# Rotary tables, gains and validity spread by TensorE from a few rows, and own tokens of x kept by a copy on the chip

## The edit

The rotary tables are cut to what differs. The row half of the angles is the same for 64 tokens on end, so its 2 x 4 rows of 64 values for each of cos and sin are read into partitions 0 and 64, with the two gain rows and the validity row; TensorE multiplies them by a row of ones, which spreads them over 64 partitions each in three banks, and ScalarE copies the banks into cos, sin, qk_gain and valid. The column half repeats in every block, and is read once (128 x 64 for each table) and copied over the four blocks by GpSimd. These small reads and those of the bias parts are issued by ScalarE at the start. TensorE does the spreading and the bias product ahead of the first transpose of x. ScalarE copies the own tokens out of each block of x into h before that block is squared in place, and the second read of x is gone.

```diff
@@ -103,6 +103,10 @@
 PAIRS = NT // 2
 
 B_Q, B_T, B_KV = (0, 1), (2, 3), 4
+B_ANGLES, B_GAINS, B_VALID = 1, 4, 5
+ANGLES_W = 2 * TT * HD // 2
+GAINS_W = 2 * HD
+ROWS_W = ANGLES_W + GAINS_W + BAND
 B_OUT, B_TR, B_UP, B_DOWN, B_PLE, B_NORM = (1, 3), (4, 5), (6, 7), (0, 1), (2, 3), 2
 KBT_BANK = (7, 4)
 S_BANK = (0, 1, 2, 3, 5, 6, 7, 4)
...
@@ -161,7 +165,9 @@
         probs = sb("probs", [P, NA, SEQ], f32, at=at)
         pt = [sb(f"pt{r}", [P, TT, 2, P], f32, at=at) for r in range(2)]
         raw_last = sb("raw_last", [P, len(LAST), D], f32, at=at2)
-        assert at == at2 == place
+        rope_col = sb("rope_col", [P, 2, HD // 2], f32, at=at3)
+        wide_rows = sb("wide_rows", [P, ROWS_W], f32, at=at3)
+        assert at == at2 == place and at3[0] <= place[0]
 
 
         at = list(place)
...
@@ -236,8 +242,8 @@
         slot_in = [sem(f"slot_in{s}") for s in range(SLOTS)]
         first_x_in, first_w_in = ([sem(f"first_{a}_in")] for a in "xw")
         last_in = [sem(f"last_in{b}") for b in range(CB)]
-        consts_in = {n: sem(f"{n}_in") for n in ("ident", "attn_g", "rope", "qk_g", "sinks", "bias_parts", "valid", "p", "later_g",
-                                                 "h", "final_g", "ple_g")}
+        consts_in = {n: sem(f"{n}_in") for n in ("ident", "attn_g", "rope_col", "wide_rows", "sinks", "bias_parts", "p", "later_g",
+                                                 "final_g", "ple_g")}
         ones_ready, gain_mm, gain_wide = sem("ones_ready"), sem("gain_mm"), sem("gain_wide")
         zeros_ready, fold_ready, power_ready, turn_ready = sem("zeros_ready"), sem("fold_ready"), sem("power_ready"), sem("turn_ready")
         tr_done, x_hi_done, xt_done, x_lo_done = sem("tr_done"), sem("x_hi_done"), sem("xt_done"), sem("x_lo_done")
...
@@ -245,7 +251,8 @@
         x_squared, x_summed, x_mean, x_normed = sem("x_squared"), sem("x_summed"), sem("x_mean"), sem("x_normed")
         bias_mm, bias_sum, bias_out, bias_in, bias_ready = (sem("bias_mm"), sem("bias_sum"), sem("bias_out"), sem("bias_in"),
                                                             sem("bias_ready"))
-        tables_ready = sem("tables_ready")
+        rows_mm, rows_wide, cols_wide, tables_ready, x_kept = (sem("rows_mm"), sem("rows_wide"), sem("cols_wide"), sem("tables_ready"),
+                                                               sem("x_kept"))
         h_squared, norm_mm, norm_mean, norm_ready = sem("h_squared"), sem("norm_mm"), sem("norm_mean"), sem("norm_ready")
         va_done, ka_done, ka_squared, ka_mean, ka_normed = (sem("va_done"), sem("ka_done"), sem("ka_squared"), sem("ka_mean"),
                                                             sem("ka_normed"))
...
@@ -307,20 +314,13 @@
             def load(u):
                 if BEFORE[u] is not None:
                     kind, n = BEFORE[u]
+                    if kind == "x":
+                        sp.wait_ge(x_kept, n + 1)
                     sp.wait_ge(*((x_squared, TT * (n + 1)) if kind == "x" else (pv_done, PAIRS // 2) if kind == "pv" else used(n)))
                 sp.dma_start(raw_of(u), weights[u]).then_inc(slot_in[SLOT[u]], 16)
 
             def load_x(b):
                 sp.dma_start(raw[:, b, :].rearrange("p (t c) -> p t c", t=TT), x_v[:, :, cols(b)]).then_inc(slot_in[b], 16)
-
-            def load_folded(dst, src, done):
-                for s in range(2):
-                    sp.dma_start(dst[rows(s), :], src[:, s * FOLD:(s + 1) * FOLD]).then_inc(consts_in[done], 16)
-
-            def load_bias_parts():
-                sp.dma_start(table[:, :], rel_bias_table).then_inc(consts_in["bias_parts"], 16)
-                sp.dma_start(onehot[:, :], c_onehot).then_inc(consts_in["bias_parts"], 16)
-                sp.dma_start(mask_row[:, :], c_mask.to_broadcast([HEADS, PITCH])).then_inc(consts_in["bias_parts"], 16)
 
             def store_bias():
                 sp.wait_ge(bias_sum, 1)
...
@@ -339,29 +339,22 @@
             sp.dma_start(raw[:, 0, :].rearrange("p (t c) -> p t c", t=TT), x_v[:, :, cols(0)]).then_inc(first_x_in[0], 16)
             sp.dma_start(raw_of(0), weights[0]).then_inc(first_w_in[0], 16)
             load_x(1)
-            load_bias_parts()
             late = min(u for u in range(U_OUT, UNITS) if BEFORE[u] and BEFORE[u][0] == "u" and BEFORE[u][1] >= ATTENTION_DONE)
             for u in range(1, UNITS - 1):
                 load(u)
                 if u in (5, 10):
                     load_x(u // 5 + 1)
+                if u == 2:
+                    for i, angles in enumerate((c_cos, c_sin)):
+                        by_column = bass.AP(tensor=angles.tensor, offset=HD // 2, ap=[[0, 2], [HD, P // 2], [1, HD // 2]])
+                        sp.dma_start(rope_col[:, i, :], by_column).then_inc(consts_in["rope_col"], 16)
                 if u == 7:
                     store_bias()
-                if u == 16:
-                    sp.dma_start(cos[:, :, :], c_cos.rearrange("(t p) c -> p t c", p=P)).then_inc(consts_in["rope"], 16)
-                if u == 17:
-                    sp.dma_start(sin[:, :, :], c_sin.rearrange("(t p) c -> p t c", p=P)).then_inc(consts_in["rope"], 16)
-                if u == 18:
-                    sp.dma_start(qk_gain[:, 0, :], q_norm_g.to_broadcast([P, HD])).then_inc(consts_in["qk_g"], 16)
-                    sp.dma_start(qk_gain[:, 1, :], k_norm_g.to_broadcast([P, HD])).then_inc(consts_in["qk_g"], 16)
                 if u == U_OUT - 1:
                     load_bias()
 
                     logits = bass.AP(tensor=sink_logits.tensor, offset=0, ap=[[0, TOK], [1, 2], [1, HEADS - 1]])
                     sp.dma_start(sink[:, :], logits).then_inc(consts_in["sinks"], 16)
-                    sp.dma_start(valid[:, :], c_valid.to_broadcast([P, BAND])).then_inc(consts_in["valid"], 16)
-                if u == U_OUT + 6:
-                    load_folded(h, x[OWN0:OWN0 + TOK, :], "h")
                 if u == U_OUT + 7:
                     sp.dma_start(p_tok[:, :], p).then_inc(consts_in["p"], 16)
                     sp.dma_start(norm_g[:, 1, :], mlp_norm_g).then_inc(consts_in["later_g"], 16)
...
@@ -387,8 +380,11 @@
             def halves(t):
                 return t.rearrange("p (a x c) -> p a x c", a=2, x=2)
 
-            pool.wait_ge(consts_in["qk_g"], 32)
-            pool.wait_ge(consts_in["rope"], 32)
+            pool.wait_ge(consts_in["rope_col"], 32)
+            for i, angles in enumerate((cos, sin)):
+                pool.tensor_copy(angles[:, :, HD // 2:], rope_col[:, i, :].unsqueeze(1).to_broadcast([P, TT, HD // 2])).then_inc(cols_wide, 1)
+            pool.wait_ge(cols_wide, 2)
+            pool.wait_ge(rows_wide, 3)
             t_own = OWN0 // P
             pool.tensor_tensor(q_cos[:, :], cos[0:TOK, t_own, :], qk_gain[0:TOK, 0, :], ALU.mult).then_inc(tables_ready, 1)
             for i in range(2):
...
@@ -417,7 +413,7 @@
             pool.wait_ge(q_mean, 1)
             pool.tensor_tensor(q_rstd[:, :], q_ms[:, :], half_power[0:TOK, 0:HEADS], ALU.pow).then_inc(q_normed, 1)
             pool.wait_ge(bias_in, 16 * HEADS // 2)
-            pool.wait_ge(consts_in["valid"], 16)
+            pool.wait_ge(rows_wide, 4)
             pool.wait_ge(pv_done, 1)
             for n in range(HEADS // 2):
                 pool.tensor_tensor(bias[:, n, :], bias[:, n, :], valid[:, :], ALU.add).then_inc(bias_ready, 1)
...
@@ -456,6 +452,8 @@
                 hi, lo = w_hi[:, s % W_RING, :], w_lo[:, SLOT[u], w]
                 pe.wait_ge(x_hi_done, s + 1)
                 pe.wait_ge(w_hi_done, s + 1)
+                if s == 0:
+                    pe.wait_ge(rows_wide, 4)
                 for j in range(tiles):
                     pe.matmul(bank[:, B_KV + j, :], x_hi[:, s % X_RING, j * P:(j + 1) * P], hi, start=k == 0, stop=False)
                 pe.wait_ge(w_lo_done, s + 1)
...
@@ -476,21 +474,30 @@
 
             def keep_warm(n):
                 for i in range(n):
-                    pe.matmul(bank[rows(i % 2), 0, :], zeros[:, 0:TOK], zeros[:, :].unsqueeze(1).to_broadcast([P, CB, P]), start=True, stop=True)
+                    pe.matmul(bank[rows(i % 2), 7, :], zeros[:, 0:TOK], zeros[:, :].unsqueeze(1).to_broadcast([P, CB, P]), start=True, stop=True)
 
             pe.wait_ge(zeros_ready, 1)
             keep_warm(WARM_UP)
+            pe.wait_ge(ones_ready, 1)
+            pe.wait_ge(consts_in["wide_rows"], 80)
+            at_ = 0
+            for b, w in ((B_ANGLES, ANGLES_W), (B_GAINS, GAINS_W), (B_VALID, BAND)):
+                for s in range(2):
+                    first = slice(s * TOK, s * TOK + 1)
+                    last = pe.matmul(bank[rows(s), b, 0:w], ones[first, :], wide_rows[first, at_:at_ + w], start=True, stop=True)
+                at_ += w
+                last.then_inc(rows_mm, 1)
+            pe.wait_ge(consts_in["bias_parts"], 48)
+            pe.matmul(bank[0:HEADS, B_Q[0], :], table[:, :], onehot[:, :], start=True, stop=True).then_inc(bias_mm, 1)
```

(35 more changed lines are left out.)

## The computation

```python
u = rmsnorm(h, attn_norm_g[i])
proj = u @ w_in[i]                       # 2048 -> 3072: q, k, v of head groups A and B
# group A: global attention, per-head rmsnorm of q and k, then a 2-D rotation
q = apply_axial_rope(rmsnorm(q, g_q).transpose(0, 2, 1, 3), tabs)
k = apply_axial_rope(rmsnorm(k, g_k).transpose(0, 2, 1, 3), tabs)
#   tabs: the first half of a head turns by the token's grid row (token // 64),
#   the second half by its column (token % 64)
# group B: attention in a window of 128, with relative bias, range mask and a sink logit
s = jnp.where(mask, s + bias, NEG_INF)
h = h + jnp.concatenate([oa, ob], axis=-1) @ w_out[i]
m = rmsnorm(h, mlp_norm_g[i])
h = h + jnp.square(jax.nn.relu(m @ w_up[i])) @ w_down[i]      # 2048 -> 8192 -> 2048
e = rmsnorm(p[i] @ ple_w[i], ple_norm_g[i])
gate = jax.nn.sigmoid(rmsnorm(h, gate_norm_g[i]) @ w_gate[i])
h = h + gate * e
return rmsnorm(h, final_norm_g)
```

## The kernel as it stood

| | |
|---|---|
| median of 3 runs | 629.96 us (628.18 to 632.13) |
| profiled execution, its own time | 624.8 us |
| its span, slowest core (others) | 623.0 us (618.4 to 620.8) |
| PE, DVE, ACT, POOL busy | 469.6, 95.4, 87.9, 17.3 us |
| GB/s in slices 5 to 10 of 40 (62 to 156 us) | 314, 290, 285, 324, 306, 333 |
| bytes moved by DMA per core | 202.52 MB, mean 325 GB/s |
| share of SyncE's queue in 16 engines' span | 96.5% |
| chain that ended last | DMA 59%, PE 19%, DVE 2% |

### One profiled run, no edit

One profiled execution on the slowest core, in us unless ns is written; L12 is line 12 of the kernel. 1 busy time (PEld: TensorE's weight loads), 2 busy tenths in 40 slices (PEclk: granted clock), 3 DMA queues, 4 the chain that ended last, 5 costly groups with the idle time before them and its releaser, 6 DMA issues.

```text
span 623.0 us, 4948 instructions; the slowest of 8 cores (618.4 to 623.0 us)
## 1 busy us (share of the span) xinstructions
PE 469.6 (75%) x2036; PEld 186.9 (30%) x2036; DVE 95.4 (15%) x176; ACT 87.9 (14%) x211; POOL 17.3 (3%) x24
## 2 busy tenths in 40 slices
PE   7999996799999997666666576666676666667563
PEld 3675554585443331111121111121111112112111
DVE  2453328861501000000000000000000000001002
ACT  2342336651400120000010000010000001001002
POOL 0000031120000000000000000000000000000001
PEclk9999998999999999999999989989989999999998
DMA  7999999999999999999999999999999999999981
GB/s 224 340 347 333 314 290 285 324 306 333 344 342 349 343 336 328 345 343 346 346 325 340 343 346 351 337 324 348 344 347 349 330 328 349 343 348 350 320 309 54
DMA packets 32830, 202.52 MB, mean 325 GB/s; under 512 B 4020, under 2 KB 6132, under 8 KB 9128
## 3 DMA queue, kind: packets, MB, share of 16 engines
q1 hardware_dynamic: 32648, 201.94, 96.5%
q10 hardware_dynamic: 160, 0.26, 0.1%
HBM read 201.65 MB, written 0.54 MB: 325 GB/s over the span
## 4 chain that ended last, share of the span: by engine, by line
DMA 59%; PE 19%; DVE 2%; ACT 1%; issue 1%; POOL 0%; SPq 0%; POOLq 0%; DVEq 0%; ACTq 0%
DMA raw_late<-in_weights 37%; DMA raw<-in_weights 21%; PE bank L438 12%; PE bank L460 1%; PE bank L463 1%; PE bank L466 1%; PE bank L570 1%; PE bank L548 1%; PE bank L643 1%; SPq L311 0%; ACT junk L736 0%; PE bank L561 0%; DVE bias L976 0%; DVE row_max L978 0%; POOL q_rstd L418 0%
## 5 line engine op out<-in xcount | busy, mean ns | idle before, releaser
L438 PE MATMUL bank<-raw,act_a 128*64 128x512 f32 x392 | 93.2, 602 | 42.8 <-DMA raw<-in_weights 42.3
L438 PE MATMUL bank<-raw,act_b 128*64 128x512 f32 x392 | 96.0, 614 | 34.2 <-DMA raw<-in_weights 33.2
L438 PE MATMUL bank<-raw_late,act_b 128*64 128x512 f32 x184 | 45.4, 615 | 17.2 <-DMA raw_late<-in_weights 17.1
L438 PEld LDWEIGHTS bank<-raw,act_a 128*64 128x64 f32 x392 | 24.7, 136 | 109.6 <-DMA raw<-in_weights 69.7
L438 PE MATMUL bank<-raw_late,act_a 128*64 128x512 f32 x176 | 42.5, 603 | 16.4 <-DMA raw_late<-in_weights 16.4
L438 PEld LDWEIGHTS bank<-raw,act_b 128*64 128x64 f32 x392 | 25.2, 137 | 97.6 <-issue 50.8
L1061 DVE TENSOR_SCALAR y<-bank,rstd 128x512 f32<-128x512 f32 x4 | 3.0, 751 | 287.2 <-PE bank L438 287.2
L835 ACT ACTIVATE y<-bank,rstd 128x512 f32<-128x512 f32 x4 | 2.7, 687 | 293.0 <-PE bank L438 293.0
L460 PE MATMUL bank<-w_hi,x_hi 128*128 128x512 f32 x112 | 34.3, 423 | 7.5 <-ACT w_hi L705 7.5
L463 PE MATMUL bank<-w_lo,x_hi 128*128 128x512 f32 x112 | 31.6, 399 | 0.1
L466 PE MATMUL bank<-w_hi,x_lo 128*128 128x512 f32 x112 | 31.4, 397 | 0.0
(11 more groups left out here) (145 smaller groups left out, 258.9 us busy)
## 6 DMA issues: line engine op xcount, KB each, us to landing
raw<-in_weights SPq DMA_DIRECT2D x123, 1024.0 KB, 32.3
raw_late<-in_weights SPq DMA_DIRECT2D x46, 1024.0 KB, 32.8
raw_last<-in_weights SPq DMA_DIRECT2D x16, 1024.0 KB, 33.4
raw<-in_x SPq DMA_DIRECT2D x4, 1024.0 KB, 18.9
raw_late<-in_weights SPq DMA_DIRECT2D x4, 256.0 KB, 27.5
bias<-bias_scratch SPq DMA_DIRECT2D x4, 192.0 KB, 22.7
h<-in_x SPq DMA_DIRECT2D x2, 256.0 KB, 27.1
cos<-in_c_cos SPq DMA_DIRECT2D x1, 256.0 KB, 25.5
```

Of the source, the lines that this page charges most:

```text
L438: last = pe.matmul(bank[rows(b // 2), banks[b % 2], :], act, raw_of(u)[:, cols(b)], start=start, stop=stop)
```

## A guess before measuring

It took the kernel to be bound by its stream of weights where the change acts: 4.8 us less transfer, 0 to 2 us lost to idling early, so about 4 us less, 626.0 us, with 622 to 630 in 8 of 10 cases.

## Timing with the edit

Change in run time: +0.77%.

The changed kernel took 633.38 us (median of 16 runs, 631.38 to 641.10) and the kernel before 628.00 us (median of 16, 625.75 to 632.13) in the same comparison: ratio 1.0077, 95% interval 1.0056 to 1.0098. The ratio leaves out ten executions of the changed kernel, nine in which one of the two dies (cores 0 to 3 and 4 to 7) lasted over 1% longer than the other at a lower clock and one over 1.5% above the fastest; the medians of all executions, above, stand at 1.0086. The profiled execution took 632.14 us, its cores 619.2 to 630.3 us. The prediction was 626.0 us.

A forecast was written before the change was run, and what follows sets the result against it.

The forecast's parts named there:

- The end falls when the last byte has passed, plus what the DMA engines idled: Stream of weights, 300 to 600 us: DMA busy throughout at 340 GB/s, so transfer plus DMA idling sets the end.
- 4.8 us less transfer: Whole DMA stream: about 1.3 MB less, 3.8 us at 340 GB/s, plus an estimated 1 us for short, slower packets.
- TensorE's chain starts about 2 us later: Before the first transpose: seven added products, some 4.7 us, about 3 us hidden behind waits for x and first weights.
- x_rstd can run near 86 us; the key chain moves up by 4 to 6 us: End of first stage: early tables let x_rstd run near 86 instead of 92.2 us; value copies and key chain 4 to 6 us earlier.
- 0 to 2 us lost to idling early: Early DMA idling: 0 to 2 us set against the saved transfer, with attention-stage slots free 2 to 3 us sooner.
- The range: Whole kernel: 622 to 630 us in 8 of 10 cases; chance of slower by over 1% 0.06, within 1% 0.70.
- The way to slower: Late start reaches every slot release, DMA runs dry at 70 and 140 us: 2 to 3 us added, 632.5 us.

## Looking back

### Why the prediction was wrong

The main cause is that TensorE's first stage started late, because the spreading products in front of it waited for their rows. The five small reads that they need landed 10.6 to 13.7 us into the kernel, behind large reads that were issued beside them, and the first key and value product came at 21.9 us instead of 13.0 us (medians of the eight cores). The stage ended 12 us later, the attention stage gave its slots back at 150.7 instead of 140.9 us, and the DMA engines idled from 126 to 160 us: share 0.49 against 0.99 on the slowest core. In later runs on one chip, holding back the start of the kernel before by 14.1 us, and nothing else, cost 9.1 us (1.0152). On the same chip, in two comparisons, the changed kernel took 1.0009 times the kernel before as it is and 0.9946 times it with the spreading and bias products moved behind the first key and value steps. So the late start takes the whole gain. The rest of the loss, from 1.0009 to the measured 1.0077, went with a lower clock of the first stage, and what brought that clock is open.

- **"The end falls when the last byte has passed, plus what the DMA engines idled"** held. From 160 to 600 us the DMA share is 1.00 on every core of both kernels, so what idles ahead of 160 us is not made up. Medians of the cores: 597.9 us of transfer and 21.6 us of rest before, 590.0 and 34.9 us after. The rest is the span less the transfer, so these only divide the 5.4 us by which the span grew into 7.9 us saved and 13.3 us added; the device time grew by as much (5.38 us).
- **"4.8 us less transfer"** held or was somewhat small: 7.9 us in the measured comparison. On the chip of the later runs it was 4.7 us, from 597.3 us in the kernel before with its start held back to 592.6 us in the changed kernel.
- **"TensorE's chain starts about 2 us later" is the step that failed.** The sum counted the seven products at 4.7 us (by their widths 4.6 us; they take 3.1 us at the full clock), hid about 3 us of them behind waits that the kernel before shows as 1.08 and 1.39 us, and took the rows to be there when TensorE was. It had no term for their landing. TensorE waited 6.88 us for them on the slowest core (3.5 us on the core that waited least), its granted clock was 0.77 and 0.59 in the stretches around that wait where the kernel before had 1.00, and the products and transposes behind it ran slower: the start came 8.9 us later. With the rows read ahead of x, the products ended at 10.5 us on the slowest core, the first key and value product came at 16.5 us in the median, and the time was 0.9960 times that of the kernel before. The Trainium skill, "DMA: Bandwidth & Descriptors", section "Issuing engines are not separate DMA queues", says that DMAs issued by different engines run on the same 16 DMA engines and interleave, and that a second issuing engine saves only issue time; by that, the rows had to share with x and the weights, and both placements agree with it (rows used from 10.6 to 13.7 us beside the large reads, from 6.0 to 7.6 us ahead of them).
- **"x_rstd can run near 86 us; the key chain moves up by 4 to 6 us"** had the right mechanism and the wrong size. The wait of x_rstd behind the tables did vanish: it now follows the last square by 0.8 us, where the median core of before took 3.9 us and only the slowest core 7.0 us. But VectorE scales the keys after a product of the query norm, which comes no earlier; from the last square to the inverse norm of the keys the kernel before took 12.5 us and the changed one 11.1 us, and 10.8 us when it was run again, so 1.4 to 1.7 us were gained. Against them stand the products themselves: with the spreading and bias products moved into the stage, the stage from first product to last square took 75.6 us instead of 72.1 us.
- **"0 to 2 us lost to idling early"** missed for the same reason. The idle that was added is more than the transfer that was saved: 13.3 us in the measured comparison, 8.1 us when the changed kernel was run again. About 2 us of it lie at 16 to 28 us, where the share is 0.83 against 1.00 before (means of the cores), behind the two small reads of the column angles. The sum had no term for these either; whether they cost time at the end was not isolated.
- **The range.** About half of the miss goes with the clock. Run again on the chip of the later runs the changed kernel, start just as late, took 1.0009 (0.9977 to 1.0040) with the first stage at a granted clock of 1.00 and 72.0 us long. In the measured comparison that stage ran at 0.86 on cores 0 to 3 and about 0.95 on cores 4 to 7 (60 to 100 us) and took 77.3 to 78.2 us and 74.2 to 74.3 us on them, and the time was 1.0077. Late start alone cancels the saved transfer; late start and lower clock give the measured loss. That the clock made the difference is read from two comparisons set side by side, not from a run that changed it. Whether the change brought that clock is open. It was steady there: cores 0 to 3 had 0.83 to 0.95 over the span in each of the changed kernel's 16 executions, and 0.98 to 0.99 in the one execution of the kernel before whose clock is on record. But the changed kernel on two chips later ran the stage at 1.00, and a late start added to the kernel before did not lower it from 60 to 100 us.
- **The way to slower** was named ("the late start carries through to every slot release, the DMA engines run dry at 70 and 140 us") and is what happened at 126 to 160 us. At 70 us they did not run dry: from 60 to 100 us the share was 0.96 to 1.00 over the cores, above the 0.94 to 0.98 of the kernel before. The way was priced at 2 to 3 us, from a start 2 us late.

### What to carry to other kernels

A product placed ahead of the first real work brings the wait for its operand with it. Read from the trace when that operand will land, not only what the product costs, and count small reads that are issued beside megabytes of others as landing among them: here 3.1 us of products cost 8.9 us of start. If small constants are needed first, issue them first (0.9960 times the kernel before, although x then lands later), or use them a step or two into the stage, where they have long landed (0.9946). And a kernel bound by its stream of weights still has a point where the stream needs the slots of a compute-bound stage; saved bytes ahead of it count only if that stage ends no later.

### What the runs showed of the hardware beyond that

TensorE's clock after a wait was part of what the wait cost. After 6.88 us without work the granted clock was 0.50 (1.2 GHz) from 14 to 22 us, while TensorE worked, and 1.00 (2.4 GHz) from 24 to 30 us. In the slow stretch 8 transposes took 1.97 us in place of 1.06 us. On the chip of the later runs, with 8 more of the products of zeros by which the kernel keeps TensorE busy at its start, the first product came 2.6 us earlier, and the time fell by 0.3 to 0.4%.

The granted clock can stay at about 0.81, below the full 2.4 GHz, through a dense stage, for two cores and not for their neighbours: in one execution with the spreading products behind the first steps cores 4 and 5 ran at 0.79 to 0.81 from 24 to 126 us while cores 6 and 7 of the same die had 1.00 up to 100 us. It mattered only where TensorE was the limit. Held up to 160 us, it let core 4 end 18 to 19 us after cores 3 and 6. But in the profile of the kernel before cores 6 and 7 ran at 0.82 from 160 to 300 us, with a DMA share of 1.00, while cores 4 and 5 had 0.99 to 1.00, and all four ended within 1.4 us of each other. The Trainium skill, "TensorE: Matmul & The Clock Gate", section "Seeing it yourself", names a current limit that takes a whole die to 13/16 of the clock, 0.8125, once three of its cores run dense products. The figure agrees with the 0.81 here; the whole die does not, as only two of its four cores were held in both executions.

The two reads of the column angles, 32 KB each in short packets, stood in SyncE's queue between units of 1,024 KB. The issue of the unit behind them took 14.49 us, up to 23.0 us, and the DMA engines nearly stopped towards its end (timeline and one stretch of the changed kernel, slowest core):

```profile
6.79 1.70 SPq L350 DMA_DIRECT2D rope_col<-in_c_sin  x1
8.53 14.49 SPq L320 DMA_DIRECT2D raw<-in_weights  x1
22.00:24.00 2.00, 2.00 (x9) 0.52 (x6) 1.70 (x3) 0.72 (x2) 0.00 (x0) 0.88 0.09 25
```

The rates were 192, 25 and 120 GB/s from 20 to 22, 22 to 24 and 24 to 26 us; the changed kernel with its products behind the first steps shows the same dip (232 and 67 GB/s from 20 to 24 us), the kernel before, even with its start held back, does not (324 to 344 GB/s). That it costs time at the end was not isolated; it may be part of the 3.7 us by which the rest of the span, in which SyncE's queue moves nothing, is longer in the kernel with its products behind the first steps than in the kernel before (25.3 against 21.6 us).
